# The first stage of a macaron decoder step: gathers one by one, position bias on TensorE, norm from token rows

**Profiler page.** How to read it: one execution, slowest core, us unless ns; L and a number is a source line. 1 busy time by engine, 2 the same in 40 slices (tenths; PEclk the granted TensorE clock), 3 DMA queues, 4 the chain that set the end, 5 groups by cost and what they waited for, 6 DMA issues and landing times.

```text
span 1539.9 us, 27584 instructions
## 1 busy us (share of the span) xinstructions
PE 1482.3 (96%) x11500; PEld 1377.8 (89%) x11500; DVE 642.2 (42%) x996; ACT 538.7 (35%) x808; POOL 504.8 (33%) x222
## 2 busy tenths in 40 slices
PE   4899999999999999999899999999899999999998
PEld 4899999999999999994376666999899999999997
DVE  5777533220234652953045553211584332023353
ACT  5566644311223222213344443432334432122221
POOL 3100644443444333410100001444444445344440
PEclk9999999999999999999979999999999999999999
DMA  6731132331323523227833331333232233222221
GB/s 192 253 131 55 55 110 82 119 100 55 105 87 103 198 83 83 84 110 276 301 124 132 134 136 60 97 89 102 84 109 83 82 126 95 81 82 82 95 69 55
DMA packets 125457, 173.08 MB, mean 112 GB/s; under 512 B 11658, under 2 KB 118850, under 8 KB 122236
## 3 DMA queue, kind: packets, MB, share of 16 engines
q1 hardware_dynamic: 121372, 121.98, 25.3%
q0 software_dynamic: 3456, 50.33, 8.1%
q10 hardware_dynamic: 576, 0.00, 0.0%
HBM read 168.55 MB, written 7.95 MB: 115 GB/s over the span
## 4 chain that ended last, share of the span: by engine, by line
PE 92%; DVE 3%; DMA 2%; ACT 1%; issue 1%; SPq 0%; ACTq 0%; DVEq 0%
PE bank L1468 69%; PE bank L1410 5%; PE bank L1354 5%; PE bank L1658 2%; PE bank L1626 2%; PE bank L1671 2%; PE bank L1570 2%; DMA GB<-cache_sel_kv,idx 1%; PE bank L1598 1%; DMA XC<-cache_cmp_kv,idx 1%; PE bank L1618 1%; PE bank L1654 1%; PE bank L1673 0%; DVE XT1l L922 0%; DVE tmp L990 0%
## 5 line engine op out<-in xcount | busy, mean ns | idle before, releaser
L540 POOL TENSOR_TENSOR wlo<-raw,whi 128x1024 fp32r<-128x1024 f32 (+3 forms) x183 | 460.6, 2518 | 633.5 <-ACT whi L644 633.1
L644 ACT ACTIVATE whi<-raw 128x1024 fp32r<-128x1024 f32 (+3 forms) x183 | 196.5, 1075 | 655.4 <-PE bank L1468 649.2
L1468 PE MATMUL bank<-xh,whi 128*128 128x260 f32 (+1 forms) x2032 | 410.0, 283 | 2.9 <-issue 1.1
L1468 PE MATMUL bank<-xh,wlo 128*128 128x260 f32 (+1 forms) x2032 | 409.4, 283 | 0.0
L1468 PE MATMUL bank<-xl,whi 128*128 128x260 f32 (+1 forms) x2032 | 408.7, 283 | 0.0
L1468 PEld LDWEIGHTS bank<-xh,whi 128*128 128x128 f32 (+1 forms) x2032 | 312.6, 188 | 5.1 <-issue 2.2
L1468 PEld LDWEIGHTS bank<-xh,wlo 128*128 128x128 f32 (+1 forms) x2032 | 312.4, 188 | 0.3
L1468 PEld LDWEIGHTS bank<-xl,whi 128*128 128x128 f32 (+1 forms) x2032 | 311.6, 188 | 0.3
L1010 DVE TENSOR_TENSOR tmp<-bank,rr 128x520 f32<-128x520 f32 x88 | 61.6, 700 | 276.6 <-PE bank L1468 275.9
L1468 PE MATMUL bank<-hl,whi 128*128 128x260 f32 x704 | 141.9, 283 | 0.0
L1468 PE MATMUL bank<-hh,wlo 128*128 128x260 f32 x704 | 141.6, 282 | 0.0
(11 more groups left out here) (273 smaller groups left out, 1881.9 us busy)
## 6 DMA issues: line engine op xcount, KB each, us to landing
raw<-ffn_w_gate SPq DMA_DIRECT2D x22, 1024.0 KB, 5.3
raw<-ffn_w_up SPq DMA_DIRECT2D x22, 1024.0 KB, 5.3
raw<-w_mix_in SPq DMA_DIRECT2D x17, 1024.0 KB, 5.1
raw<-ffn_w_down SPq DMA_DIRECT2D x8, 1536.0 KB, 6.5
raw<-ffn_w_down SPq DMA_DIRECT2D x8, 1280.0 KB, 5.8
wt<-win_kv_sample SPq DMA_DIRECT2D x16, 512.0 KB, 3.9
raw<-w_mix_out SPq DMA_DIRECT2D x4, 1024.0 KB, 4.9
win_kv_sample<-state_win_kv SPq DMA_DIRECT2D x1, 4088.0 KB
```

The source lines that it names most:

```text
L540: pool.tensor_tensor(tile(wlo, w, k, u), raw_tile(u), tile(whi, w, k, u).bitcast(F32), ALU.subtract)\
L644: act.activation(dst, src, ACT.Copy).then_inc(hi_done, 1)
L1468: ins = pe.matmul(acc(g)[0:m, h, :], w[:, u % WS, c, 0:m], x[:, c, h * HT:(h + 1) * HT], start=(c == 0 and n == 0), stop=(c == k - 1 and n ...
```

**Old kernel.**

| what | value |
| --- | --- |
| time, median of 3 runs | 1542.16 us (1540.8 to 1542.84) |
| span of the profiled execution | 1539.9 us |
| TensorE matmul busy | 1482.3 us, 96% |
| VectorE busy | 642.2 us, 42% |
| ScalarE busy | 538.7 us, 35% |
| GpSimd busy | 504.8 us, 33% |
| chain that ended last, share of TensorE | 92% |

**Reference program.**

```python
def rmsnorm(x, g):
    return x * rsqrt(mean(x * x, -1) + EPS) * g

def half_ffn(x, g, w_gate, w_up, w_down):
    h = rmsnorm(x, g)
    return x + 0.5 * ((silu(h @ w_gate) * (h @ w_up)) @ w_down)

def compress(rows, w1, w2, pe):              # once for keys, once for values
    chunks = rows.reshape(b, n_chunks, 16, KV_HEADS, HEAD_DIM)
    part = einsum('bcsgd,rsdh->bcrgh', chunks, w1)
    hid = einsum('rsd,rsdh->h', pe, w1)      # position bias, one vector of 128
    for r in range(2):
        hid = hid + part[:, r:r + n_cmp, r]
    return silu(hid) @ w2

past = cache_cmp[page_table]
kc, vc = compress(keys of past, ...), compress(values of past, ...)
x = half_ffn(x, norm_ffn1, ...)
```

**Change tried.** The second gather is issued once the first has landed; the weights of the values' net, x and the constants are loaded behind the first and third gather; the keys' weights go through ScalarE's queue. The position bias is 16 accumulating matmuls of one column for each net (`bias`), the keys' before the first row groups, the values' between the first two `first` calls. The first `first` call starts after 4 turned row groups instead of 8; its followers turn the rest, the second two groups at a time. The first norm's sums of squares come from x as it was loaded, by ScalarE in the last two sequences; VectorE inverts 5 columns, and TensorE spreads them by matmuls of ones with a diagonal.

```diff
@@ sync (DMA queue)
+            sp.dma_start(sub[:, :], a["c_sub"]).then_inc(ptab_loaded, 16)
             load_pages(sp, 0)
...
-            for k, n in enumerate(("k", "v")):
-                sp.dma_start(w1[:, k, :, :], ...).then_inc(w1_loaded[k], 16)
+            sp.wait_ge(xc_loaded[0], 16)
+            sp.dma_start(w1[:, 1, :, :], w1_rows(1)).then_inc(w1_loaded[1], 16)
...
+            sp.wait_ge(xc_loaded[0], 32)
+            sp.dma_start(xr[:, :, :], a["x_prompt"]...).then_inc(x_loaded, 16)
+            sp.dma_start(xrs[:, :], a["x_sample"]...).then_inc(x_loaded, 16)
...
-            sp.wait_ge(hpe_done, 1)
-            sp.dma_start(xr[:, :, :], ...)
...
             sp.wait_ge(w1_lo, 2)
+            sp.wait_ge(hpe_done, 2)
             ffn_loads(L_F1, ...)
@@ gpsimd
-            for b in range(2):
-                gather(XC[b], 0, b, xc_loaded[b])
-            for k in range(2):
-                (split of w1 k)
+            gather(XC[0], 0, 0, xc_loaded[0])
+            split_w1(0)
+            pool.wait_ge(xc_loaded[0], 16)
+            gather(XC[1], 0, 1, xc_loaded[1])
+            split_w1(1)
...
-            for c in range(DC):
-                (square of chunk c of xT)
+            lo(U_F1)
@@ scalar
             load_pages(act, 1)
+            act.dma_start(w1[:, 0, :, :], w1_rows(0)).then_inc(w1_loaded[0], 16)
...
+            def token_square(t):
+                if t:
+                    act.wait_ge(x_sq, t)
+                p = P if t < QT else DB
+                act.activation(xsq[0:p, :], xr[:, t, :] if t < QT else xrs[:, :], ACT.Square,
+                               accum_out=st5[0:p, t:t + 1]).then_inc(x_sq, 1)
...
             rows_hi(0)
-            rows_hi(4)
+            row_hi(4)
             split_w1(1)
+            for n in range(5, 8):
+                row_hi(n)
+            hidden(0, 0)
+            bias(1)
             rows_hi(8)
+            rows_hi(12)
+            hidden(1, 0)
...
+            token_square(QT)
+            act.wait_ge(x_ms, 2)
+            act.activation(st5[:, :], st5[:, :], ACT.Sqrt).then_inc(x_std, 1)
@@ vector
-                ps_.did(tt(wpe[:, :, :], w1[:, k, :, :], pet[:, k, :]..., ALU.mult))
-                dve.tensor_reduce(wps[:, k, :], wpe..., AX.X, ALU.add).then_inc(wps_ready, 1)
...
-                        tt(ssq[:, :], ssq[:, :], sq[c % 2][:, :], ALU.add)
...
+            dve.wait_ge(x_sq, QT + 1)
+            ts(st5[:, :], st5[:, :], 1.0 / D, EPS, ALU.mult, ALU.add).then_inc(x_ms, 1)
             compressed(1, DB - 2)
+            dve.wait_ge(x_std, 1)
+            dve.reciprocal(st5[:, :], st5[:, :]).then_inc(x_r, 1)
+            dve.wait_ge(x_r, 1)
+            for t in range(QT):
+                ts(rdg[:, t, :], ident[:, :], st5[:, t:t + 1], None, ALU.mult).then_inc(x_diag, 1)
...
-            stats(0)
+            dve.wait_ge(grp_done, G_ST[0] + 2)
+            dve.tensor_copy(rr[:, :], flat(G_ST[0], T)).then_inc(acc_free, 1)
@@ tensor
-            for n in range(8):
+            def bias(k):
+                pe.wait_ge(w1_loaded[k], 16)
+                for j in range(16):
+                    ins = pe.matmul(bank[:, 6 + k, 0:1], w1[:, k, j, :], pet[:, k, j:j + 1], start=(j == 0), stop=(j == 15))
+                ins.then_inc(hpe_done, 1)
+            pe.wait_ge(sc_ready, 1)
+            bias(0)
+            for n in range(4):
                 turn_rows(n)
-            pe.wait_ge(sc_ready, 1)
             pe.wait_ge(w1_lo, 1)
             pe.wait_ge(w2_loaded, 32)
-            first(0, 0, rows=8)
-            pe.wait_ge(wps_ready, 2)
-            for k in range(2):
-                ins = pe.matmul(bank[:, 6, k:k + 1], wps[:, k, :], ones[:, 0:1], start=True, stop=True)
+            first(0, 0, rows=4)
+            bias(1)
             pe.wait_ge(w1_lo, 2)
+            first(1, 0, rows=8, other=(0, 0), per=2)
             with pe.Fori(0, DB // 2 - 1) as i:
                 for b in range(2):
-                    first(1, b, i, 8 * b + 12, (0, b))
                     first(0, b + 1, i, 8 * b + 16, (1, b))
-            first(1, DB - 2, rows=8 * DB - 4, other=(0, DB - 2))
+                    first(1, b + 1, i, 8 * b + 20, (0, b + 1))
```

More of the change, by code:

```diff
@@ L222, in build @@
         xrs = at("xrs", T0, [DB, D])
-        wpe = at("wpe", A0 + 32768, [P, 16, P])
-        wps = at("wps", A0 + 40960, [P, 2, P])
         SH = [at(f"SH{k}", T0 + 4096 + 2048 * k, [P, KVH, NCMP]) for k in range(2)]
@@ L228, in build @@
         scr = at("scr", T0 + 10240, [DB, 2 * DCV])
+        xsq = at("xsq", T0 + 10240, [P, D])
+        rdg = at("rdg", A0, [P, QT, P])
+        rds = at("rds", A0 + 2048, [DB, DB])
         GB = [at(f"GB{k}", W0 + 16384 * k, [NCH, CH, ROW]) for k in range(2)]
@@ L292, in build @@
         xt_tp, xt_hi, xt_lo, w1_hi, w1_lo = map(sem, ("rows_turned", "rows_hi", "rows_lo", "w1_hi", "w1_lo"))
-        w2_loaded, sq_ready, x_sum = map(sem, ("w2_loaded", "sq_ready", "x_sum"))
+        w2_loaded = sem("w2_loaded")
         w1_loaded = [sem("w1k_loaded"), sem("w1v_loaded")]
         hid_done, hid_act, cmp_done, cmp_ev = map(sem, ("hid_done", "hid_act", "cmp_done", "cmp_emptied"))
-        pe_tp, pe_ev, pe_step, wps_ready, hpe_done, hpe_ready = map(
-            sem, ("pe_turned", "pe_emptied", "pe_step", "wps_ready", "hpe_done", "hpe_ready"))
+        pe_tp, pe_ev, hpe_done, hpe_ready = map(sem, ("pe_turned", "pe_emptied", "hpe_done", "hpe_ready"))
+        x_sq, x_ms, x_std, x_r, x_diag, rr_ready = map(sem, ("x_squared", "x_ms", "x_std", "x_r", "x_diag", "rr_ready"))
         hi_done, lo_done, grp_done, acc_free = map(sem, ("hi_done", "lo_done", "grp_done", "acc_free"))
@@ L357, in load_pages, with w1_rows @@
                               allow_slow_non_contiguous=True).then_inc(ptab_loaded, 16)
+        def w1_rows(k):
+            return a[f"w_cmp{'kv'[k]}1"][0].rearrange("r s d h -> (r s d) h").rearrange("(j p) h -> p j h", p=P)
         block = ctx.enter_context(nc.Block())
@@ L363, in _ @@
         def _(sp):
+            sp.dma_start(sub[:, :], a["c_sub"]).then_inc(ptab_loaded, 16)
             load_pages(sp, 0)
-            sp.dma_start(sub[:, :], a["c_sub"]).then_inc(ptab_loaded, 16)
             sp.dma_start(ident[:, :], a["c_ident"]).then_inc(ident_loaded, 16)
-            sp.dma_start(scr[:, :], a["state_conv"][0].rearrange("b k d -> b (k d)")).then_inc(cmpw_loaded, 16)
             for k, n in enumerate(("k", "v")):
                 sp.dma_start(per[:, k, :], a[f"pe_cmp{n}"][0].rearrange("(j r) d -> j (r d)", r=2)).then_inc(cmpw_loaded, 16)
-            for k, n in enumerate(("k", "v")):
-                sp.dma_start(w1[:, k, :, :], a[f"w_cmp{n}1"][0].rearrange("r s d h -> (r s d) h")
-                             .rearrange("(j p) h -> p j h", p=P)).then_inc(w1_loaded[k], 16)
+            sp.dma_start(scr[:, :], a["state_conv"][0].rearrange("b k d -> b (k d)")).then_inc(cmpw_loaded, 16)
+            sp.wait_ge(xc_loaded[0], 16)
+            sp.dma_start(w1[:, 1, :, :], w1_rows(1)).then_inc(w1_loaded[1], 16)
             for k, n in enumerate(("k", "v")):
                 sp.dma_start(w2[:, k, :], a[f"w_cmp{n}2"][0]).then_inc(w2_loaded, 16)
+            sp.wait_ge(xc_loaded[0], 32)
+            sp.dma_start(xr[:, :, :], a["x_prompt"][0].rearrange("(t p) d -> p t d", p=P)).then_inc(x_loaded, 16)
+            sp.dma_start(xrs[:, :], a["x_sample"][:, 0, :]).then_inc(x_loaded, 16)
             for k, n in enumerate(("norm_ffn1", "norm_mix", "norm_ffn2", "norm_final")):
@@ L384, in _ @@
                 sp.dma_start(t[:], a[n]).then_inc(const_loaded, 16)
-            sp.wait_ge(hpe_done, 1)
-            sp.dma_start(xr[:, :, :], a["x_prompt"][0].rearrange("(t p) d -> p t d", p=P)).then_inc(x_loaded, 16)
-            sp.dma_start(xrs[:, :], a["x_sample"][:, 0, :]).then_inc(x_loaded, 16)
             def slot_free(n, i=None, units=0):
@@ L557, in _, with split_w1 @@
             pool.wait_ge(idx_ready, 1)
-            for b in range(2):
-                gather(XC[b], 0, b, xc_loaded[b])
-            for k in range(2):
+            def split_w1(k):
                 pool.wait_ge(w1_hi, k + 1)
                 pool.tensor_tensor(w1l[:, k, :, :], w1[:, k, :, :], w1h[:, k, :, :].bitcast(F32), ALU.subtract).then_inc(w1_lo, 1)
+            gather(XC[0], 0, 0, xc_loaded[0])
[3 more added lines that the diff above has]
+            split_w1(1)
             for b in range(2, DB):
@@ L651, in _ @@
                            bank[:, 4, 64:128].rearrange("p (k c b) -> p k c b", k=2, c=4), ACT.Copy).then_inc(sc_ready, 1)
+            def bias(k):
+                act.wait_ge(hpe_done, k + 1)
+                act.activation(hpe[:, k:k + 1], bank[:, 6 + k, 0:1], ACT.Copy).then_inc(hpe_ready, 1)
+                act.wait_ge(hpe_ready, k + 1)
             def split_w1(k):
@@ L668, in first_x, with row_hi @@
                     split_x(0, c)
+            def row_hi(n, i=0):
+                act.wait_ge(xt_tp, i * 16 + (n + 1))
```

(99 more changed lines are left out.)

**Effect.** Change in run time: -0.26%.

| what | before | after |
| --- | --- | --- |
| time, median of 20 runs | 1542.21 us (1538.92 to 1544.46) | 1538.54 us (1533.82 to 1541.19) |
| ratio, 95% interval | | 0.9974 (0.9967 to 0.9980) |
| span of the profiled execution | 1539.9 us | 1537.0 us (its own time 1539.24 us) |
| first row groups turned from | 20.43 us | 21.37 us |
| second product starts | 45.27 us | 39.46 us |

The kernel is faster by 3.7 us at the median, 3.1 to 5.1 us by the interval; 10.2 us were forecast, with a range of 4.2 to 16.2 us. A product is one `first` call on TensorE: the first two are the keys and the values of the first sequence, the third is the first of the second sequence; from there the loop repeats every 15.73 us in both kernels.

A forecast was written before the change was run, and what follows sets the result against it. TensorE was taken to bound the kernel, leaving gains only in the first 54 us and at the hand-over; 8.4, 1.3 and 0.7 us summed to 10.4 us, giving 1532 us, range 1526 to 1538.

The forecast's parts named there:

- the wait for the bias: Before the steady loop: TensorE's 5.50 us wait for VectorE's position bias, with some 3 us more lost at the slower clock.
- the values' bias: Between the first two products: said to take 4 us on TensorE, so the second product starts near 37 us.
- the first product takes 9 us: Keys of the first sequence: the product was said to start near 24 us, not 29, and take about 9 us.
- the loop stays as it is: The steady loop, where TensorE works without gaps from about 54 us, was said to be unchanged.
- the rival that was feared: Slower, 1547 us: one-column matmuls keep the clock low, bias takes 8 us, later loads delay each fourth gather; chance 0.04.
- The step that failed in its mechanism: Second product: runs mostly at the fast clock but turns four row groups more, a net gain of 1.3 us.
- The step that cost most: Start of the kernel: first row groups at about 18.5 us, behind a keys' bias of 8 or 4 us.
- The first gather did land near 17 us: Start of the kernel: the first gather, waited for until 20.43 us before, was said to land near 17 us.
- The hand-over to the feed-forward block: Sums of squares leave VectorE's chain (165.25 to 175.3 us); TensorE's own work ends near 174.7 us, so 0.7 us gained.
- 8.4 us forecast for the second product's start: First stage: the second product was to start near 37 us instead of 45.4 us, a gain of 8.4 us.

**Why the prediction was wrong.**

A product here is TensorE's hidden-layer work for the keys or the values of one sequence. The first product is the keys of the first sequence, the second its values, the third the keys of the second sequence, from which on the loop is steady. A row group is a piece of gathered rows that TensorE turns for a product.

**The main cause of the gain.** The position bias left VectorE. In the kernel before, TensorE waited 5.50 us for it and then ran at the lower of the clock's two levels, so that the second product took 10.25 us (45.27 to 55.52 us). In the windows the columns are stretch, length, busy time of PE, PEld, DVE, ACT and POOL, granted clock, DMA share and GB/s:

```profile
45.27 0.56 PE L1410 MATMUL bank<-XT1h,w1h 128*128 128x254 f32 x1
55.52 0.36 PE L1410 MATMUL bank<-XT0h,w1h 128*128 128x254 f32 x1
45.00:47.50 2.50, 2.50 (x12) 2.50 (x13) 2.41 (x5) 1.93 (x3) 0.00 (x0) 0.50 1.00 406
47.50:50.30 2.80, 2.80 (x15) 2.80 (x14) 2.48 (x4) 1.22 (x2) 0.00 (x0) 0.50 0.80 282
```

With the bias on TensorE as the only edit the kernel took 1535.59 us against 1542.02 us (ratio 0.9966, 0.9954 to 0.9977): the second product started 3.2 us earlier and, at a granted clock of 1.00, took 7.90 us. The whole change gave 0.9974 (0.9967 to 0.9980) and, in a second measurement, 0.9961 (0.9949 to 0.9974). The other parts (gathers one by one, an earlier first product, the norm from token rows) add nothing that these measurements can show. They were not timed without the move of the bias.

**What was right.** That the change acts in the first 55 us; that the wait for the bias goes; that the values' bias takes about 4 us on TensorE (3.63 us, and 4.75 us in a second execution); that the first product takes 9 us (26.82 to 35.97 us); that the loop stays as it is. Of the rival that was feared, one half came: the clock fell within or behind the values' bias. The other half, later loads holding up each later gather, did not: from the third product to the end of the feed-forward block's first unit TensorE took 123.86 us before and 123.94 us after.

**The step that failed in its mechanism: the second product was to gain a net 1.3 us and lost 1.0 us.** It was said to run mostly at the fast clock, which was to give back some 3 us, with four row groups more to turn. It took 11.29 us against 10.25 us: eight row groups are turned in it, and the granted clock was 0.50 from 40.7 to 44.1 us, behind the values' bias. The four groups cost what was reckoned. Where the clock stayed at 1.00, the product took 7.90 us with four groups (the bias moved alone) and 9.64 us with eight (the changed kernel with 15 of the 16 matmuls of the keys' bias left out). The clock is what was mis-sized: its return gave 2.35 us (10.25 less 7.90 us) and not 3 us, and beside the 9.64 us the changed kernel lost 1.65 us again, or 2.1 us in a second execution (11.72 us). A fast clock alone doesn't mend it: with the 16 matmuls of the values' bias spread over the product before, the clock stayed at 1.00 and the product still took 10.86 us, because TensorE then waited for VectorE's row groups. Turning groups later is no gain: in the kernel before they were turned while VectorE set the pace.

**The step that cost most: the first row groups were to be turned from 18.5 us on.** They came at 21.37 us. TensorE forms the keys' bias ahead of them, and the prediction priced that at 8 or 4 us without saying when its inputs would be there. It took 6.99 us, so it had to start at 11.5 us; it started at 14.52 us. The conv state (the short convolution's state), which is turned ahead of it, landed at 12.84 us, and the bias has to wait for the keys' weights too, which landed at about 12.9 us (with the bias alone in the old order of loads it started at 13.05 us, released by them). This is why the second product started at 39.46 us and not at 37 us. The first gather did land near 17 us, as said, and by the trace it was worth nothing: with the first two gathers issued together again the row groups started at 21.32 us. With 15 of the 16 matmuls of the keys' bias left out they started at 17.67 us.

The Trainium skill, "DMA: Bandwidth & Descriptors", section "Issuing engines are not separate DMA queues", states that transfers started by the scalar, sync or gpsimd engine run on the same 16 DMA engines and interleave. The trace agrees: 32 KB of conv state on SyncE's queue took 7.3 us to land beside 1 MB of weights issued 1.6 us ahead of it on ScalarE's queue; in the kernel before, issued at 4.80 us and ahead of the weights, it had landed by 8.53 us. No run moved this load alone.

**The hand-over to the feed-forward block, which was to gain 0.7 us.** Net, none was gained (123.86 against 123.94 us from the third product on; 123.84 us with the bias moved alone and the norm as before). VectorE's sums left the chain, and TensorE's wait for the last compressed values fell from 0.97 to 0.38 us. But it still waited 0.7 us for the last x chunk, the spread of the inverse roots takes 1.20 us on TensorE where the old sum took 0.88 us, and just behind the start of the third product 0.3 us was lost (4.21 against 3.90 us to the end of the values' second layer).

```profile
178.51 0.88 PE bank L1451 x4
```

The account by the trace: 8.4 us forecast for the second product's start, 5.8 us found; 1.3 us forecast in it, 1.0 us lost; 0.7 us at the hand-over, none. That makes 4.7 us at 175 us, where 10.4 us were forecast. The range began at 4.2 us of gain, and the median of 3.7 us fell outside it: every term was taken at the value that nothing else held up. In the second measurement the unaltered kernel took 1537.02 us, just inside the range, so by how much the range was missed is within the scatter; that about half of the forecast gain is absent is not.

**What stays open.** The two profiled executions of the changed kernel ended 2.9 and 2.7 us ahead of the one before, though at the third product one was 4.8 and the other 3.3 us ahead. In between lies the sparse attention. At its first gather (666.04 us before) they were 4.5 and 3.0 us ahead, at a later one (805.29 us before) 3.0 and 3.3 us; with the bias moved alone the lead went from 5.6 to 6.4 us there. Every trace has a stretch at the lower clock in it (0.50 to 0.60 on average from 770 to 790 us). So differences of 1 to 3 us in the first stage, such as the 3.3 us by which the third product came earlier with 15 of the 16 matmuls of the keys' bias left out, can be read in the trace but were not told apart in the times. The low clock behind the values' bias came in both executions of the changed kernel, with the first two gathers together and with eight row groups turned ahead of the first product; it did not come with the bias alone, nor with the keys' bias cut to one matmul, though the values' same 16 matmuls stood in one stretch there. What decides it was not found.

**What to carry to other kernels.**

When a first wait is shortened, look for what else stands ahead in the program order of the engine that waited, and when its inputs land: here the gather came 2.7 us sooner and the engine was held by a bias whose inputs landed at 12.9 us. Moving work out of a stretch where another engine sets the pace puts it on the path later, so an earlier start is worth only what the whole sequence, up to the steady loop, gains. Price a new instruction stream once at each of the clock's two levels: the bias took 6.99 us in one place and 3.47 us in another.

**What the runs showed of the hardware.**

At the start of the program the granted clock can't always be read from the windows: in the first execution of the changed kernel it stands at 1.00 while the matmuls run at half the pace. Twelve product matmuls take 2.90 us at 26.82 us and 1.41 us from 32.43 us on; the 32 records of a bias take 6.99 us and later 3.47 us. The window of the first product's start:

```profile
26.80:29.70 2.90, 2.88 (x13) 2.90 (x14) 2.66 (x4) 0.84 (x2) 0.00 (x0) 1.00 0.60 254
```

The clock varies between executions of one kernel. The first twelve product matmuls took 2.90 us in one execution and 2.01 us in the other. The later fall of the clock came at 40.7 us in one and at about 38 us in the other, each time with TensorE's matmul row busy throughout, during or just behind the one-column matmuls. The Trainium skill, "TensorE: Matmul & The Clock Gate", "Part 1: The HAM clock gate", states that the number of slow matmuls at the start of one kernel varies from run to run. The first twelve product matmuls of these two executions agree.
